# Gate and up tiles of the second feed-forward as high and low parts, with thirteen landing places

## The edit

The 44 gate and up tiles of the second feed-forward become split tiles: high parts on ScalarE, low parts on VectorE, in the ring of four, with `own_linear` on a split operand `x2_parts`. VectorE adds the two halves of each PSUM result into `gate_h` or `up_h`. The down tiles, `pb`, `pa` and `out` stay float32. The first seven tiles from the last two of `pb` on land in 3 + 4 places as before; the rest take turns in 6 + 3 places. `x2` itself moves to another buffer, since it is still needed for the residual sum.

```diff
-XB_PLACES = 10
-WHOLE = ("pb", "pa", "out", "f2", "d2")
+XB_PLACES = 6
+WHOLE = ("pb", "pa", "out", "d2")
...
+SPLIT_MAIN = [n for n in SPLIT if n < W_TAIL]
+UP2 = [n for n in SPLIT if n >= W_TAIL]
...
-TAIL_PLACES = tail_places()
+RING_ORDER = sorted(RING_LAST, key=lambda slot: RING_LAST[slot])
+TAIL_FIRST = [RAW_SLOT[n] for n in SPLIT_MAIN[-RAW:]] + [RAW + r + h * RING for r in RING_ORDER[:2] for h in range(2)]
+TAIL_ROUND = [RAW + 2 * RING + k for k in range(XB_PLACES)] + list(range(RAW))
...
+for k, n in enumerate(UP2):
+    RING_SLOT[n] = (RING_ORDER[2:] + RING_ORDER[:2])[k % RING]
+    RING_BEFORE[n] = UP2[k - RING] if k >= RING else max(
+        m for m in range(n) if (m < W_TAIL and RING_SLOT[m] == RING_SLOT[n])
+        or (m >= W_TAIL and PLACE_OF[m] in (RAW + RING_SLOT[n], RAW + RING + RING_SLOT[n])))
...
         def place_free(sp, n):
...
+            elif PLACE_BEFORE[n] is None:
+                sp.wait_ge(S["w_used"], XB_DONE)
+            elif split(PLACE_BEFORE[n]):
+                sem, count = low_done(PLACE_BEFORE[n])
                 sp.wait_ge(S[sem], count)
             else:
-                sp.wait_ge(S["w_used"], XB_DONE)
+                sp.wait_ge(S["w_used"], PLACE_BEFORE[n] + 1)
...
         def mix_act(act):
+            highs_to(act, UP2[RING - 1] + 1)
             ln_act_square(act, 1, x1o, lsq)
             ln_act_rstd(act, 1, 7, tlog[:, 0, :], tlog[:, 1, :])
+            for kb in range(KB):
+                ln_act_shift(act, 1, x1o, x2_parts[:, kb, 0, :], kb, "x2_hi")
             for kb in range(KB):
                 ln_act_shift(act, 1, x1o, x2[:, kb, :], kb, "x2_done")
...
         def mix_dve(dve):
...
+                if m % 2 and m < KB - 1:
+                    lows_dve(dve, UP2[m // 2] + 1)
             ln_dve_centre(dve, 1, x1o, 6)
-            for kb in range(KB):
-                ln_dve_scale(dve, 1, x1o, tlog[:, 1, :], kb)
+            lows_dve(dve, UP2[RING - 1] + 1)
+            for kb in range(KB + 1):
+                if kb < KB:
+                    ln_dve_scale(dve, 1, x1o, tlog[:, 1, :], kb)
+                if kb:
+                    dve.wait_ge(S["x2_hi"], kb)
+                    dve.scalar_tensor_tensor(out=x2_parts[:, kb - 1, 1, :], in0=x1o[:, kb - 1, :],
+                                             scalar=lnp[:, 5, kb - 1:kb], in1=x2_parts[:, kb - 1, 0, :].bitcast(F32),
+                                             op0=ALU.add, op1=ALU.subtract).then_inc(S["x2_lo"], 1)
...
             def up(j):
-                for k, sem in ((0, "g_silu"), (1, "h_done")):
+                for k, sem in ((0, "g_sum"), (1, "u_sum")):
                     if j >= 2:
                         pe.wait_ge(S[sem], j - 1)
-                    whole_linear(pe, PLACE["f2", j, k], 2 * k + j % 2, x2, "x2_done" if j == 0 and k == 0 else None)
+                    own_linear(pe, PLACE["f2", j, k], 2 * k + j % 2, lambda kb: x2_parts[:, kb, :, :], NQ,
+                               ("x2_lo", range(1, KB + 1)) if j == 0 and k == 0 else None)
...
         def ff2_act(act):
             for j in range(FT):
-                act.wait_ge(S["w_used"], used("f2", j, 0))
+                act.wait_ge(S["g_sum"], j + 1)
                 if j >= 2:
                     act.wait_ge(S["h_done"], j - 1)
-                act.activation(gated_h[:, j % 2, :], ps[:, j % 2, 0:NQ], ACT.Silu).then_inc(S["g_silu"], 1)
+                act.activation(gated_h[:, j % 2, :], gate_h[:, j % 2, :], ACT.Silu).then_inc(S["g_silu"], 1)
+                for n in UP2[RING + 2 * j:RING + 2 * j + 2]:
+                    highs_to(act, n + 1)
...
         def ff2_dve(dve):
             for j in range(FT):
+                if j >= 2:
+                    dve.wait_ge(S["g_silu"], j - 1)
+                dve.wait_ge(S["w_used"], used("f2", j, 0))
+                both_halves(dve, gate_h[:, j % 2, :], j % 2, NQ).then_inc(S["g_sum"], 1)
+                some = UP2[RING + 2 * j - 2:RING + 2 * j] if j else []
+                for n in some[:1]:
+                    lows_dve(dve, n + 1)
                 dve.wait_ge(S["w_used"], used("f2", j, 1))
+                both_halves(dve, up_h[:, j % 2, :], 2 + j % 2, NQ).then_inc(S["u_sum"], 1)
+                dve.wait_ge(S["u_sum"], j + 1)
                 dve.wait_ge(S["g_silu"], j + 1)
...
                 dve.scalar_tensor_tensor(out=hidden_h[:, j % 3, :], in0=gated_h[:, j % 2, :], scalar=0.5,
-                                         in1=ps[:, 2 + j % 2, 0:NQ], op0=ALU.mult, op1=ALU.mult).then_inc(S["h_done"], 1)
+                                         in1=up_h[:, j % 2, :], op0=ALU.mult, op1=ALU.mult).then_inc(S["h_done"], 1)
+                for n in some[1:]:
+                    lows_dve(dve, n + 1)
```

More of the change, by code:

```diff
@@ L176 @@
 RING_HALF, RING_SLOT, RING_BEFORE = ring_places()
-RAW_SLOT = {n: k % RAW for k, n in enumerate(SPLIT)}
-RAW_BEFORE = {n: SPLIT[k - RAW] if k >= RAW else None for k, n in enumerate(SPLIT)}
+RAW_SLOT = {n: k % RAW for k, n in enumerate(SPLIT_MAIN)}
+RAW_BEFORE = {n: SPLIT_MAIN[k - RAW] if k >= RAW else None for k, n in enumerate(SPLIT_MAIN)}
 RING_LAST = {RING_SLOT[n]: n for n in range(W_TAIL)}
[L182 to L187, removed]
-TAIL_PLACES = tail_places()
+RING_ORDER = sorted(RING_LAST, key=lambda slot: RING_LAST[slot])
+TAIL_FIRST = [RAW_SLOT[n] for n in SPLIT_MAIN[-RAW:]] + [RAW + r + h * RING for r in RING_ORDER[:2] for h in range(2)]
+TAIL_ROUND = [RAW + 2 * RING + k for k in range(XB_PLACES)] + list(range(RAW))
 def place_of(n):
-    if split(n):
+    if n in RAW_SLOT:
         return RAW_SLOT[n]
@@ L198, in place_of @@
         return RAW + RING_SLOT[n] + (RING if RING_HALF[n] == "low" else 0)
-    return TAIL_PLACES[(n - W_TAIL) % len(TAIL_PLACES)]
+    k = n - W_TAIL
+    return TAIL_FIRST[k] if k < len(TAIL_FIRST) else TAIL_ROUND[(k - len(TAIL_FIRST)) % len(TAIL_ROUND)]
 PLACE_OF = [place_of(n) for n in range(W_END)]
 PLACES = RAW + 2 * RING + XB_PLACES
+for k, n in enumerate(UP2):
[3 more added lines that the diff above has]
+        or (m >= W_TAIL and PLACE_OF[m] in (RAW + RING_SLOT[n], RAW + RING + RING_SLOT[n])))
+PLACE_BEFORE = {n: max((m for m in range(n) if PLACE_OF[m] == PLACE_OF[n]), default=None) for n in range(W_TAIL, W_END)}
 def low_by(n):
@@ L280 @@
     "bz_small", "bz_out", "bz_done", "b_capped", "b_e", "b_l", "b_sp", "b_scan", "b_loga", "b_a", "b_turned", "b_at", "b_pair", "b_o",
-    "pb_done", "mix_a", "mix_done", "res_done", "x2_done", "g_silu", "h_done", "y_sum", "out_saved",
+    "pb_done", "mix_a", "mix_done", "res_done", "x2_hi", "x2_lo", "x2_done", "g_sum", "u_sum", "g_silu", "h_done", "y_sum", "out_saved",
 ] + [f"xa_in{k}" for k in range(KB)] \
@@ L339, in build @@
             x1o, mixr = sb("x1o", [P, KB, NQ], F32, c), sb("mixr", [P, KB, NQ], F32, c)
-            x2 = sb("x2", [P, KB, NQ], F32, c)
+            x2_parts = sb("x2_parts", [P, KB, 2, NQ], F32R, c)
         hold_ab = sb("hold_ab", [P, KB * TB])
@@ L352, in build @@
         with ExitStack() as c:
+            gate_h, up_h = sb("gate_h", [P, 2, NQ], F32, c), sb("up_h", [P, 2, NQ], F32, c)
             gated_h, hidden_h = sb("gated_h", [P, 2, NQ], F32, c), sb("hidden_h", [P, 3, NQ], F32, c)
@@ L377, in build @@
             tlog = sb("tlog", [P, 2, NQ], F32, c)
+        with ExitStack() as c:
+            x2 = sb("x2", [P, KB, NQ], F32, c)
         hold_aa = sb("hold_aa", [P, KB * TA])
@@ L430, in place_free @@
         def place_free(sp, n):
-            if split(n):
+            if n in RAW_BEFORE:
                 if RAW_BEFORE[n] is not None:
@@ L437, in place_free @@
                 sp.wait_ge(S["w_used"], RING_BEFORE[n] + 1)
[L438 to L441, removed]
+            elif RAW <= PLACE_OF[n] < RAW + 2 * RING:
+                sp.wait_ge(S["w_used"], RING_LAST[(PLACE_OF[n] - RAW) % RING] + 1)
+            elif PLACE_BEFORE[n] is None:
+                sp.wait_ge(S["w_used"], XB_DONE)
+            elif split(PLACE_BEFORE[n]):
+                sem, count = low_done(PLACE_BEFORE[n])
                 sp.wait_ge(S[sem], count)
-            elif PLACE_OF[n] < RAW + 2 * RING:
-                sp.wait_ge(S["w_used"], RING_LAST[(PLACE_OF[n] - RAW) % RING] + 1)
             else:
-                sp.wait_ge(S["w_used"], XB_DONE)
+                sp.wait_ge(S["w_used"], PLACE_BEFORE[n] + 1)
         def load_tile(sp, n):
@@ L456, in high_act @@
         def high_act(act, n):
-            if n < W_TAIL and split(n):
+            if n < W_END and split(n):
                 landed(act, n)
```

## The program it belongs to

```python
x = layer_norm(ALPHA * x + 0.5 * swiglu_half(x, w_ff1_up, w_ff1_down), ln1_g, ln1_b)
h = x @ w_in                                  # q, k, v, conv_in, gates
mix = (sigmoid(g_a) * (attention @ w_proj_a) + sigmoid(g_b) * conv_out) @ w_out
x = layer_norm(ALPHA * x + mix, ln2_g, ln2_b)
# the second feed-forward, where the change acts
gate, up = split(x @ w_ff2_up, 2)             # 22 hidden blocks of 128 each
x = layer_norm(ALPHA * x + 0.5 * ((silu(gate) * up) @ w_ff2_down), ln3_g, ln3_b)
```

## The kernel as it stood

| what | value |
|---|---|
| time, median of 3 runs | 1314.14 us |
| profiled execution: its own time, span | 1314.36 us, 1312.3 us |
| granted TensorE clock of each core | 0.997 to 0.998 |
| busy share of the span: TensorE, VectorE, ScalarE, GpSimd | 98%, 47%, 37%, 25% |
| chain that ended last: TensorE's share | 92% |
| chain: matmuls of `whole_linear`, of the down tiles (L1975) | 9%, 3% |
| cast of a tile's high part, ScalarE (L462) | 1048 ns |
| traffic in three slices of the late stage | 333, 321, 330 GB/s |

### Profiler output for the unedited kernel

The page is one execution under the profiler, slowest core; times in us unless marked ns, Lnnn a source line. Parts: engine busy times, 40 slices in busy tenths (PEclk is TensorE's granted clock), DMA queues, the critical chain, the costliest instruction groups (busy, mean ns, idle before and its releaser), DMA issues.

```text
span 1312.3 us, 21833 instructions; the slowest of 8 cores (1309.4 to 1312.3 us)
## 1 busy us (share of the span) xinstructions
PE 1291.6 (98%) x9123; PEld 1254.0 (96%) x9123; DVE 621.5 (47%) x1064; ACT 488.9 (37%) x714; POOL 329.3 (25%) x169
## 2 busy tenths in 40 slices
PE   8999999999999999999999999999999999999997
PEld 7999999999999999999999988998998999999997
DVE  3324222223676785767851421468666866320001
ACT  5333442223553452534423322347436555210002
POOL 2655655557102010020134525222240000000000
PEclk9999999999999999999999999999999999999999
DMA  6654444342344452544575414112131212599950
GB/s 190 196 160 121 119 128 129 112 129 65 114 146 130 119 159 84 160 127 128 157 153 154 126 49 145 65 65 65 49 122 46 75 49 65 171 333 321 330 161 17
DMA packets 52345, 171.75 MB, mean 131 GB/s; under 512 B 7956, under 2 KB 10644, under 8 KB 52248
## 3 DMA queue, kind: packets, MB, share of 16 engines
q1 hardware_dynamic: 46304, 158.02, 39.3%
q0 software_dynamic: 2304, 8.39, 2.1%
q10 hardware_dynamic: 3640, 3.96, 1.5%
HBM read 167.92 MB, written 2.42 MB: 130 GB/s over the span
## 4 chain that ended last, share of the span: by engine, by line
PE 92%; DVE 3%; ACT 1%; DMA 1%; issue 1%; SPq 1%; POOL 0%; ACTq 0%; DVEq 0%
PE ps L529 38%; PE ps L851 11%; PE ps L555 9%; PE ps L656 7%; PE ps L542 4%; PE ps L1716 4%; PE ps L997 3%; PE ps L1707 3%; PE ps L1975 3%; PE ps L544 2%; PE ps L1511 1%; DMA acc_a<-in_xa_t 1%; PE ps L1778 1%; PE ps L1762 1%; PE ps L1233 1%
## 5 line engine op out<-in xcount | busy, mean ns | idle before, releaser
L467 POOL TENSOR_TENSOR wl<-raw,wh 128x1024 fp32r<-128x1024 f32 x117 | 282.5, 2427 | 587.8 <-ACT wh L462 587.4
L462 ACT CAST wh<-raw 128x1024 fp32r<-128x1024 f32 x202 | 208.9, 1048 | 345.8 <-PE ps L529 130.0
L529 PE MATMUL ps<-xb,wh 128*128 128x320 f32 x1408 | 266.0, 310 | 0.0
L529 PEld LDWEIGHTS ps<-xb,wh 128*128 128x128 f32 x1408 | 220.3, 188 | 4.6 <-issue 4.0
L529 PE MATMUL ps<-xa,wh 128*128 128x388 f32 x800 | 206.9, 340 | 0.7 <-POOL wl L467 0.7
L529 PE MATMUL ps<-xb,wl 128*128 128x320 f32 x704 | 160.3, 309 | 0.0
L529 PEld LDWEIGHTS ps<-xa,wh 128*128 128x128 f32 x800 | 145.9, 188 | 1.0 <-issue 1.0
L529 PE MATMUL ps<-xa,wl 128*128 128x388 f32 x400 | 136.0, 340 | 0.0
L467 DVE TENSOR_TENSOR wl<-raw,wh 128x1024 fp32r<-128x1024 f32 x85 | 103.1, 1222 | 39.0 <-ACT wh L462 38.7
L529 PEld LDWEIGHTS ps<-xb,wl 128*128 128x128 f32 x704 | 117.8, 188 | 0.0
L928 DVE TENSOR_TENSOR acc_b<-acc_b,ps 128x640 f32<-128x640 f32 x80 | 65.6, 821 | 98.2 <-PE ps L851 98.2
(11 more groups left out here) (259 smaller groups left out, 2286.0 us busy)
## 6 DMA issues: line engine op xcount, KB each, us to landing
raw<-in_w_tiles SPq DMA_DIRECT2D x214, 512.0 KB, 4.2
w_tail<-in_w_tiles SPq DMA_DIRECT2D x40, 512.0 KB, 10.5
w_ring<-in_w_tiles SPq DMA_DIRECT2D x38, 512.0 KB, 8.3
acc_b<-in_xb_t SPq DMA_DIRECT2D x8, 320.0 KB, 4.5
raw<-in_w_tiles SPq DMA_DIRECT2D x4, 256.0 KB, 7.8
acc_a<-in_xa_t ACTq DMA_DIRECT2D x4, 194.0 KB, 8.0
acc_a<-in_xa_t SPq DMA_DIRECT2D x4, 194.0 KB, 10.2
x_scratch<-cy ACTq DMA_DIRECT2D x1, 528.0 KB, 2.7
```

The costliest lines, as they stand in the source:

```text
L462: act.copy(high(n), place(PLACE_OF[n])).then_inc(S["w_high"], 1)
L467: eng.tensor_tensor(low(n), place(PLACE_OF[n]), high(n).bitcast(F32), ALU.subtract) \
L529: mm = pe.matmul(out, w(n, kb * P, (kb + 1) * P), x[:, part, kb, cols], start=(kb == 0 and k == 0), stop=(kb == KB - 1 and k == 2))
```

## Expected

The prediction took TensorE to set the pace in the second feed-forward. It added 2.6 us of rate and 3.5 us of start to 1314.1 us, giving 1320 us, 8 in 10 between 1315 and 1329.

## Timing with the edit

New time over old: 1.0068, so slower.

The changed kernel took 1323.77 us (median), the kernel before 1314.27 us; the ratio is 1.0068, with a 95% interval from 1.0057 to 1.0079, so some 8.9 us (7.5 to 10.4) slower. Single executions on both sides ran 6 to 13% longer at a lower granted clock, and the ratio leaves them out. The profiled execution of the changed kernel took 1322.96 us, its slowest core 1320.8 us, 8.5 us above the slowest core before.

A forecast was written before the change was run, and what follows sets the result against it.

The forecast's parts named there:

- half as many column products: Gate and up tiles: pairs halve the column products yet buy nothing, 1.86 us a tile against 1.80.
- The rate term: Gate and up tiles on TensorE: 44 tiles, each 0.06 us slower as pairs, about 2.6 us more on the path.
- The start term: First tile of the stage: VectorE's scale and low part take 5.6 us for eight feature blocks, about 3.5 us more.
- supply and VectorE: Second feed-forward: nine places hold at about 285 GB/s; VectorE's some 3.5 us of work per 5.5 us period stays hidden.
- The way to the slow side: Second feed-forward: transfers drain, supply falls to 240 GB/s, a block takes 6.5 us, about 1343 us; slower by over 2%: 0.08.
- the sums of the halves: VectorE, each hidden block: two short sums, about 0.35 us each as an estimate, off the path.

## Looking back

### Why the prediction was right, and which of its terms were off

The forecast was 1320 us, no change beyond 2%, from 2.6 us of slower matmuls and 3.5 us of a later start. Measured were 1323.77 against 1314.27 us, inside the range and no change beyond 2%. The mechanism, a slightly slower rate and a later start, was right. Each of its two terms was mis-sized and a third was left out. So part of the closeness is luck: 0.9 us too little in the first term and 1.45 us too much in the second partly cancel, and the range was wide enough for the 2.9 us left out.

**Main cause: pairs of a high and a low matmul are no faster here than float32 ones.** The change puts a matmul of 264 columns and one of 132 in place of a float32 matmul that shows as two passes of 132 columns, 0.225 us. A pair takes 0.234 us, so the stage cannot gain. It lost 3.5 of the slowest core's 8.45 us by this. The prediction called the pairs half as many column products; no row bears that out, as 264 + 132 columns stand against two passes of 132. With half of the columns in every pair and the same number of matmuls a pair still took 0.223 us, and its weight loads started every 0.11 us. So a matmul behind a new 128 x 128 block of weights cost about 112 ns at least, with 132 columns or with 66. Halving the columns of a pair saved 0.011 us. The Trainium skill, "TensorE: Matmul & The Clock Gate", section "LDWEIGHTS (loading the stationary operand)", sets the load time by the weight's columns at P / 1.2, about 107 ns for 128 as an estimate. The measured 112 ns at full clock is near it. At half clock the two differ: there a pair took 0.43 us, some 0.21 us a matmul. That the load itself is the floor was not tested, since no run changed the size of the weight blocks.

**The rate term was 2.6 us and is 3.5.** The prediction took 1.86 us a tile from a stretch of the chain with 24 pairs in an earlier stage. The first piece of that stretch, 0.12 us, is shorter than the 0.17 of the later ones, because that matmul started at 646.13 us, while the one in front was drawn until 646.30, and the chain gives the overlap to the one in front. The spacing inside, 0.234 us, gives 1.87 a tile and 5.54 a block; measured was 5.56 against 5.40, over 22 blocks 3.5 us. Where the last 0.02 us of a block goes is open. With the two tiles of hidden block 0 put back to float32 matmuls, and so neither the later start nor the clock, the stage was 3.35 us longer than before and the kernel took 1319.0 us.

**The start term was 3.5 us and is 2.05.** The prediction gave VectorE 0.70 us per feature block ahead of the first tile, two instructions of 0.35 us. They overlap. VectorE in the changed kernel, core 2, start and duration:

```profile
1176.34 0.35 DVE L600 SCALAR_TENSOR_TENSOR x1o<-x1o,lnp,tlog 128x132 f32<-128x132 f32 x1
1176.63 0.36 DVE L1967 SCALAR_TENSOR_TENSOR x_parts<-x1o,lnp,x_parts 128x132 fp32r<-128x132 f32 x1
1176.91 0.35 DVE L600 SCALAR_TENSOR_TENSOR x1o<-x1o,lnp,tlog 128x132 f32<-128x132 f32 x1
```

Two of them start within 0.57 us here and within 0.55 us on average over this tile, so eight feature blocks take 4.4 us and not 5.6.

**Left out: the clock, 2.9 us.** The prediction saw that TensorE waits for VectorE during the first tile, but counted only the wait. Its pairs started every 0.54 us, with 0.234 us of work in each. On four of eight cores the granted clock fell from 1.00 to 0.50 for some 7 us behind those gaps, and those cores needed 2.6 to 2.9 us more for the stage. The metric is the slowest core, so one such core is enough. With a dummy float32 matmul of 120 columns in each gap all eight cores kept the full clock and needed 129.65 to 129.67 us for the stage, where the four had needed 132.23 to 132.60. The kernel took 1321.03 us, a ratio of 1.0045 to the kernel before in place of 1.0068.

**Right: supply and VectorE.** Nine landing places in turn keep three blocks ahead: put alone into the kernel before they gave a ratio of 1.0006 (0.9996 to 1.0016), and the stage took the same 124.08 us. The way to the slow side that the prediction named, a starved TensorE at 6.5 us a block, did not come. The high and low parts of the weights and the sums of the halves (0.43 us each, where 0.35 was estimated) are hidden: TensorE was busy for 111.00 of the 111 us from 1189 us on.

The three terms make 8.45 us in the profiled execution, 3.5 + 2.05 + 2.9, which is all that the slowest core lost; the timed ratio gives 8.9 (7.5 to 10.4).

### What to carry to other kernels

With narrow operands (66 to 264 columns here) and a new weight block for each matmul, count the matmuls, not the columns: compare the start-to-start time of the two forms at full clock before trading one for the other. When a change makes a producer slower ahead of TensorE's first matmuls, price the clock as well as the wait, on the slowest core; small dummy matmuls in the gaps gave it back here. Take rates from the spacing of equal instructions within a stretch, neither from their durations nor from the seams of the chain.

### What the runs showed of the hardware

- Two cores with the same gaps, TensorE busy 3.08 and 3.10 of 4 us, met different clocks: one was granted 0.53 over the next 7 us, the other 1.00. What decides between them is not shown.
- TensorE shown as busy all the time does not bring the clock back at once. With half of the columns in the pairs all cores sat at 0.50 from 1184 to 1190 us, and one of them for 63 us, from 1182 to 1245, though busy throughout; it ended over 20 us after the others. With full columns (264 and 132) the clock of every core was back at about 1189 us. Whether the columns make the difference is not shown; the run with half of them is a single execution.
- At half clock a pair took 0.43 us against 0.234, and with half of the columns a weight load started every 0.21 us against 0.11. So what sets the 112 ns floor slows with the clock too.
